# Meta keys of a head's two components side by side, one all-row product per query tile in place of two half-row ones

**Profiler page.** One profiled execution on the slowest core, in us unless ns is written; L12 is line 12 of the kernel. 1 busy time (PEld: TensorE's weight loads), 2 busy tenths in 40 slices (PEclk: granted clock), 3 DMA queues, 4 the chain that ended last, 5 costly groups with the idle time before them and its releaser, 6 DMA issues. The chain is left out here.

```text
span 1949.8 us, 37518 instructions
## 1 busy us (share of the span) xinstructions
PE 1741.2 (89%) x14474; PEld 1621.5 (83%) x14474; DVE 1143.0 (59%) x2793; ACT 886.3 (45%) x2700; POOL 405.2 (21%) x390
## 2 busy tenths in 40 slices
PE   3899999999889998978999989999998898988796
PEld 3798998999788787857988989989998787876696
DVE  6475584345457777874175845833554576767615
ACT  4434544345425665663053444452452354656603
POOL 5430221210121001020454203113103001012044
PEclk9899999999989999999999999999998899999998
DMA  7200100100110000032122001011001000003312
GB/s 248 63 26 12 55 23 27 51 25 10 34 45 6 28 10 28 17 130 94 44 95 70 23 12 55 23 32 46 28 10 52 23 9 28 30 8 106 111 62 87
DMA packets 98192, 91.89 MB, mean 47 GB/s; under 512 B 6176, under 2 KB 88336, under 8 KB 98016
## 3 DMA queue, kind: packets, MB, share of 16 engines
q1 hardware_dynamic: 98016, 89.49, 14.1%
HBM read 68.30 MB, written 21.17 MB: 46 GB/s over the span
## 5 line engine op out<-in xcount | busy, mean ns | idle before, releaser
L798 PE MATMUL psum<-w_hi,hT_hi 128*128 128x256 f32 x2400 | 704.0, 293 | 24.3 <-DVE rb L1687 13.7
L798 PE MATMUL psum<-w_hi,hT_lo 128*128 128x256 f32 x2400 | 681.8, 284 | 0.0
L798 PE MATMUL psum<-w_lo,hT_hi 128*128 128x256 f32 x2400 | 681.3, 284 | 0.0
L798 PEld LDWEIGHTS psum<-w_hi,hT_hi 128*128 128x128 f32 x2400 | 459.8, 192 | 36.0 <-DVE rb L1687 16.7
L798 PEld LDWEIGHTS psum<-w_hi,hT_lo 128*128 128x128 f32 x2400 | 459.7, 192 | 0.0
L798 PEld LDWEIGHTS psum<-w_lo,hT_hi 128*128 128x128 f32 x2400 | 459.1, 191 | 0.0
L760 POOL CAST w_hi<-w_raw 128x512 fp32r<-128x512 f32 (+1 forms) x168 | 110.2, 656 | 1377.7 <-DMA w_raw<-in_w_in 813.2
L764 POOL TENSOR_TENSOR w_lo<-w_raw,w_hi 128x512 fp32r<-128x512 f32 (+1 forms) x168 | 211.7, 1260 | 30.9 <-DVE neg_max L1827 19.4
L1826 DVE TENSOR_REDUCE row_max<-psum 128x1 f32<-128x1024 f32 x136 | 165.4, 1216 | 33.7 <-PE psum L938 33.5
L1087 PE MATMUL psum<-vg_b,aT_b 128*128 128x128 f32 (+1 forms) x1224 | 159.4, 283 | 23.3 <-ACT aT_b L1387 23.3
L1087 PEld LDWEIGHTS psum<-vg_b,aT_b 128*128 128x128 f32 (+1 forms) x1224 | 145.3, 189 | 32.2 <-ACT aT_b L1387 28.6
(11 more groups left out here) (161 smaller groups left out, 2677.8 us busy)
## 6 DMA issues: line engine op xcount, KB each, us to landing
w_raw<-in_w_in SPq DMA_DIRECT2D x104, 256.0 KB, 3.7
h_dram<-hbuf SPq DMA_DIRECT2D x16, 512.0 KB, 2.6
w_raw<-in_w_out SPq DMA_DIRECT2D x16, 512.0 KB, 4.1
hbuf<-h_dram SPq DMA_DIRECT2D x16, 512.0 KB, 5.5
qk_b<-y_dram SPq DMA_DIRECT2D x16, 512.0 KB, 3.3
y_dram<-y_stage SPq DMA_DIRECT2D x96, 64.0 KB, 1.6
w_raw<-in_w_in SPq DMA_DIRECT2D x12, 512.0 KB, 4.5
hbuf<-in_x SPq DMA_DIRECT2D x8, 512.0 KB, 7.3
```

The source lines that it names most:

```text
L798: last = nc.tensor.matmul(out_ap, lhs[a](k), rhs[b](k), start=k == 0 and a + b == 0, stop=k == KT - 1 and b == 1)
```

**Timings so far.**

- median of 3 runs: 1952.11 us (1952.1 to 1958.83)
- the profiled execution's own time: 1951.07 us
- its span: 1949.8 us
- PE busy: 1741.2 us (89%), 14474 matmuls
- DVE, ACT, POOL busy: 1143.0, 886.3, 405.2 us
- mean granted TensorE clock: 0.966 of full speed

**Computes.**

```python
def diff_attention(q, k, v, lam, key_ok):
    """q/k (B,Lp,H,2,d), v (B,Lp,H,2d); dense bidirectional, swept over 128-query blocks."""
    ...
        s = jnp.einsum('bqhcd,bkhcd->bhcqk', q_blk, k).astype(jnp.float32) * scale
        s = jnp.where(key_ok, s, NEG)
        p = jax.nn.softmax(s, axis=-1)
        a = p[:, :, 0] - lam * p[:, :, 1]
        return jnp.einsum('bhqk,bkhv->bqhv', a.astype(v.dtype), v)
```

**Change tried.** A buffer `meta_k` holds the 16 meta keys of both components side by side, high and low: 128 rows by 32 columns for each part. In rows 0 to 63 the first 16 columns are the first component's keys and the other 16 are zero; in rows 64 to 127 it is the other way round. One matmul over all 128 rows gives both components' scores of a query tile, 32 columns, in one bank: 3 matmuls per tile instead of 6.

GpSimd fills `meta_k`: it zeroes it once per layer, after group A, and copies the four 64x16 pieces for each head, in its program behind the weight split that precedes the head. The copies wait for the release of the meta tile's bank (`qkT` of `MT`), for the products of the previous head, and each for the one before it; TensorE waits for the fourth (`b_keys`). ScalarE copies both components at once, VectorE waits for one release instead of two.

```diff
--- before.py
+++ after.py
@@ -289,8 +289,8 @@
         for x in range(TILES):
             add(("unit", l, "B0", "qk", x), x % 2)
             add(("qkT", l, "B0", x), 6)
+        add(("meta", l, "B0"), 7)
         for c in range(2):
-            add(("meta", l, "B0", c), 6 + c)
             add(("s", l, "B0", 0, c), 2 + 2 * c)
         for g, nx in b_passes(l):
             for t, made, before in b_steps(l, nx):
@@ -306,8 +306,7 @@
                 add(("aT", l, g, t, 2), 6)
                 add(("o", l, g, t), 0)
                 if nx and t == n - 2:
-                    for c in range(2):
-                        add(("meta", l, nx, c), 6 + c)
+                    add(("meta", l, nx), 7)
                 if not nx and t >= Y_LAG:
                     transposed("y", l, t - Y_LAG, (7, 6))
         for t in range(n - Y_LAG, n):
@@ -500,6 +499,8 @@
     b_junk = sb(sB, "b_junk", [P, P])
     meta_s = sb(sB, "meta_s", [P, 2, 2, TILES, META])
 
+    meta_k = sb(sB, "meta_k", [P, 2, 2 * META], F32R)
+
     qk_b = sb(sB, "qk_b", [P, 2, 4, TOK], F32R)
     sB.close()
 
@@ -542,7 +543,8 @@
     a_exp = sem("a_exp")
     a_sinks = sem("a_sinks")
     a_pv = sem("a_pv")
-    b_meta = sem("b_meta")
+    b_zero = sem("b_zero")
+    b_keys = sem("b_keys")
     b_max = sem("b_max")
     b_comb = sem("b_comb")
     b_pad = sem("b_pad")
@@ -763,6 +765,26 @@
                     beside_maximum(l, head, j, 1)
                 pool.tensor_tensor(lo, raw, hi.bitcast(F32), ALU.subtract).then_inc(w_split, 1)
 
+        def zero_meta_keys(l):
+            group_end(pool, l, "A")
+            pool.memset(meta_k[:].bitcast(F32), 0.0).then_inc(b_zero, 1)
+            pool.wait_ge(b_zero, l + 1)
+
+        def meta_keys(l, g, split_last):
+
+            pool.wait_ge(w_split, W_PIECES * (CHUNK[l, *split_last] + 1))
+            if g != "B0":
+                wait_filled(pool, ("meta", l, B_HEADS[head_no(g) - 1]))
+            wait_read(pool, ("qkT", l, g, MT))
+            n = 4 * (B_HEAD[l, g] - 1)
+            for part in range(2):
+                for c in range(2):
+                    rs = slice(c * HD, (c + 1) * HD)
+                    pool.tensor_copy(meta_k[rs, part, c * META:(c + 1) * META],
+                                     qk_b[rs, slot_of(g), 2 * part + 1, cols(MT)]).then_inc(b_keys, 1)
+                    n += 1
+                    pool.wait_ge(b_keys, n)
+
         def add_ln_bias(l, tiles):
             for t in tiles:
                 pool.wait_ge(scaled, NORM[l, t])
@@ -780,6 +802,11 @@
 
                     pool.wait_ge(seg_ready, SEG[l, "C" + g[1], 1, 1])
                 split_chunk(l, g, name, BESIDE.get((g, name)))
+                if (g, name) == ("B1", "qk"):
+                    zero_meta_keys(l)
+                    meta_keys(l, "B0", (g, name))
+                if BESIDE.get((g, name)) in B_HEADS[:-1]:
+                    meta_keys(l, B_HEADS[head_no(BESIDE[g, name]) + 1], (g, name))
             if l < DEPTH - 1:
                 split_chunk(l + 1, "C0", "qf")
                 add_ln_bias(l, range(7))
@@ -1030,17 +1057,15 @@
         def meta_scores(l, g):
 
             sl = slot_of(g)
+            key = ("meta", l, g)
             wait_read(pe, ("qkT", l, g, TILES - 1))
-            keys = [("meta", l, g, c) for c in range(2)]
-            for key in keys:
-                wait_free(pe, key)
+            pe.wait_ge(b_keys, 4 * B_HEAD[l, g])
+            wait_free(pe, key)
             for t in range(q_tiles(l)):
-                last = row_product(
-                    lambda c: psum[0:rows(t), bank(keys[c]), t * META:(t + 1) * META],
-                    lambda i, c: qk_b[c * HD:(c + 1) * HD, sl, 2 * i, cols(t)],
-                    lambda i, c: qk_b[c * HD:(c + 1) * HD, sl, 2 * i + 1, cols(MT)])
-            for key, ins in zip(keys, last):
-                ins.then_inc(filled[bank(key)], 1)
+                for i, (a, b) in enumerate(((0, 0), (1, 0), (0, 1))):
+                    last = nc.tensor.matmul(psum[0:rows(t), bank(key), t * 2 * META:(t + 1) * 2 * META],
+                                            qk_b[:, sl, 2 * a, cols(t)], meta_k[:, b, :], start=i == 0, stop=i == 2)
+            last.then_inc(filled[bank(key)], 1)
 
         def pass_b(l, g, nx):
             def scores(step):
@@ -1355,14 +1380,12 @@
             head_hi(("qkT", l, g, t), l, g, "qk", qk_b[:, slot_of(g), 0:2, cols(t)])
 
         def meta_out(l, g):
-            for c in range(2):
-                key = ("meta", l, g, c)
-                n = q_tiles(l)
-                wait_filled(act, key)
-                if n == TILES:
-                    nc.scalar.copy(meta_s[0:META, slot_of(g), c, MT, :], psum[0:META, bank(key), MT * META:TILES * META])
-                nc.scalar.copy(meta_s[:, slot_of(g), c, 0:REAL, :].rearrange("p t m -> p (t m)"),
-                               psum[:, bank(key), 0:REAL * META]).then_inc(released[bank(key)], 1)
+            key = ("meta", l, g)
+            wait_filled(act, key)
+            src = psum[:, bank(key), 0:TILES * 2 * META].rearrange("p (t c m) -> p c t m", c=2, m=META)
+            if q_tiles(l) == TILES:
+                nc.scalar.copy(meta_s[0:META, slot_of(g), :, MT, :], src[0:META, :, MT, :])
+            nc.scalar.copy(meta_s[:, slot_of(g), :, 0:REAL, :], src[:, :, 0:REAL, :]).then_inc(released[bank(key)], 1)
 
         def pass_b(l, g, nx):
             def exps(step, c):
@@ -1805,8 +1828,8 @@
 
             n = q_tiles(l)
             sl = slot_of(g)
+            wait_read(dve, ("meta", l, g))
             for c in range(2):
-                wait_read(dve, ("meta", l, g, c))
                 if n == TILES:
                     then(nc.vector.tensor_reduce(meta_max[0:META, sl, c, MT:TILES], meta_s[0:META, sl, c, MT:TILES, :],
                                                  AX.X, ALU.max))
```

**Effect.** New time over old: 1.0023, so close to no change.

| | before | after |
|---|---|---|
| median of 22 executions each, run side by side | 1952.25 us | 1957.2 us |
| lowest and highest | 1948.18, 1958.83 | 1950.04, 1963.42 |
| the profiled execution's own time | 1951.07 us | 1959.22 us |
| its span | 1949.8 us | 1957.9 us |

The ratio after to before is 1.0023, with an interval of 1.0013 to 1.0032: slower by 2.5 to 6.2 us. Forecast were +3.2 us, 1955.3 us, and a range of 1950 to 1960 us. That range holds the kernel before too, so the steps say more than the number. Single executions of either kernel lie up to 13 us apart, so one profile may not be taken for the median: the two profiled executions differ by 8.1 us.

What follows compares the result with a forecast made beforehand. TensorE, busy 89% of the span in fixed order, was taken to bound the kernel. Products 0, copies and clock at B0 1.3 + 0.6 + 1.3 - 0.2, passes 0, VectorE 0.2: +3.2 us on 1952.11, 1955.3 us; range 1950 to 1960.

Steps and rivals of the forecast that it cites:

- The products: Small-product bursts of group B: an all-row product costs 0.11 us like a pair, 27 take 3.0 us; TensorE gains nothing.
- Rival 1: Small products: a full-row product costs half a pair; sum -4.4 us, 1947.7 us; decides from 0.09 us downward; chance 0.12.
- its lower bound: Small-product bursts: paced like 16-row transposes at 0.063 us each, which would make 1.7 us of 3.0.
- The copies at B0: Head of group B, both layers: four GpSimd copies lie wholly on the path, 1.3 us each time, bounds 0.7 and 2.4.
- Rival 2: GpSimd's copies are slow: at 0.8 us each, 1965 us; decides from 0.6 us a copy up; chance 0.05.
- The copies in the passes: Six places inside the passes: copies cost nothing, up to 2.4 us fitting in 2.7 us of slack.
- The clock at B0 of layer 0: Head of group B, layer 0: clock falls when it did before, slowing part of the delayed burst; +0.6 us, bounds 0 and +1.4.
- The clock at B0 of layer 1: Head of group B, layer 1: clock low before and after; +1.3 us of copies, less 0.2 given back.
- ScalarE and VectorE: Group B: a 128x256 ScalarE copy takes 0.36 us, VectorE starts 0.11 us later; +0.2 us in all, in layer 0.
- Rival 3: Low clock hits more of six bursts in the passes, 1.54 us each; three more cost 4.6 us: 1960 us; chance 0.09.

Runs made afterwards that it cites:

- The run with one component: Kernel before with only the first component's half of each small product made, its meta scores used for both; 1952.72 us in one execution.
- twelve copies: Kernel after with GpSimd's four copies per head made three times over in one chain; 1.0083 of the kernel before, 1969.73 us.
- the run with three forms: Kernel after with 64 weight columns for head B2 and 128 streamed columns for B3, B0 and B1 unchanged; 1952.57 us in one execution.
- the second run with half rows: Kernel after with half-row products put back, without copies, at each layer's B0 alone; 1.0000 of the kernel before, this second time 1.0009.
- the kernel before with filling: Kernel before with unused dummy products on TensorE around B0 (12, 4 and 34); 0.9977 of the kernel before, 1947.85 us, again 0.9979.
- that with two copies: Kernel after with two GpSimd copies per head instead of four, plus dummy products around B0 (12, 8 and 34); 0.9989 of the kernel before, 1949.16 us.
- the filled kernel after: Kernel after with dummy products on TensorE around B0, 12 ahead of the burst; 0.9982 of the kernel before, 1950.86 us.

**Why the prediction came true, step by step.**

- **The products: right.** From the first product for B2 to ScalarE's copy 27 all-row products take 737.65 - 734.71 = 2.94 us where 27 pairs took 2.96, forecast 3.0. The run with one component shows why (halves load side by side), that with 64 weight columns shows on what the pace hangs: 0.064 us a product against 0.115 with 128, in layer 1. Rival 1, decided at 0.09 us, is out. The Trainium skill (TensorE: Matmul & The Clock Gate, section "LDWEIGHTS (loading the stationary operand)") has a load's time go by its columns and not by its rows, divided by 1.2 per ns: 0.107 us for 128 and 0.053 for 64. At the full clock the runs agree with the rule's form and lie somewhat above its figures; at the low clock 128 columns took 0.217 us, twice the figure, and there the measurement decides. One reading of the prediction was wrong here: its lower bound, 0.063 us for a 16-row transpose, counted the 9 loads that touch 0.57 us. The rows give 736.97 - 736.23 = 0.74 us for 9, 0.082 each, with 128 weight columns too, so transposes run faster than products, but less so than the bound had it:

```profile
736.23 0.73 PE L1072 MATMUL psum<-ident,p_b 16*128 16x16 f32 x9
736.97 1.47 PE L1087 MATMUL psum<-vg_b,aT_b 128*16 128x128 f32 x12
```

- **The copies at B0: right in place, a little large.** Forecast 1.3 us each, bounds 0.7 and 2.4; the wait grew by 1.22 - 0.10 = 1.12 us in both layers. A copy took 0.192 us, not 0.25. Rival 2 (0.6 us and more) is out.
- **The copies in the passes: right.** Nothing, with 1.4 us of the slack left; twelve copies found its end.
- **The clock at B0 of layer 0: mis-sized in the profiled execution.** Forecast +0.6, bounds 0 and 1.4, from a clock that falls where it fell before. In the profiled execution it fell ahead of the burst, in the part of the wait that the change adds. The way from the last low part to the first row maximum grew from 6.12 to 9.53 us, by 3.41; 1.12 of that is the wait, and the rest, 2.3 us, is the clock, above the upper bound. I had taken the low period's start as fixed and only moved the burst. It isn't fixed: with the same wait the run with three forms took 8.29 us, 2.17 more than before, of which 1.05 is the clock, inside the bounds; and the second run with half rows took 8.10 us with no copy in the way. So the copies' wait is not shown to be what brings the clock down early, and what the clock adds on average at this place stays open.
- **The clock at B0 of layer 1: too favourable.** Forecast 1.3 - 0.2 = 1.1, measured 1.53: 1.12 of wait and 0.4 more. Most of the 0.4 is that in the profiled execution of the kernel before the clock fell 0.3 us into the burst; in the two runs with half rows at B0 it fell at its start, and against their 8.20 and 8.22 us the way grew by some 1.24 us. The 0.2 that was to come back did not.
- **ScalarE and VectorE: right.** A copy of 256 columns takes 0.365 us (forecast 0.36). For B2, VectorE's first meta maximum comes 3.31 us after the burst's start before, 735.19 - 731.88, and 3.41 after (a row at 738.12).
- **Rival 3, the clock against the bursts in the passes,** came about in the profiled execution and all but cancelled itself: burst and scores for B1 and B2 of layer 0 took about 5.8 and 5.7 us where they had taken 4.87 and 4.42, those for B1 and B3 of layer 1 about 4.4 where they had taken 5.75 and 4.96. Its price per place, 1.54 us, was too high: rows 2 have some of the burst at the low clock too. The score group alone takes 2.93 us at the low clock and 1.66 at the full one, 1.27 apart.
- **Rival 1's price** doesn't follow from its own pace: 24 products at the low clock would save 24 x 2 x (0.11 - 0.063) = 2.3 us, not 2.5, and 24 at the full clock 1.1 us, so that of the wait of 1.51 only 1.1 could go. That makes -3.7 us, not -4.4, and changes nothing in the outcome.
- **The sum.** +3.2 forecast, +2.5 to +6.2 measured. The mechanism stands: the products gain nothing and the copies' wait at B0, 2.24 us in all, is lost. By the two profiled executions the copies were 0.4 too high in all and the clock about 2 too low; that these went against each other is in part luck. By the table of five executions the clock's part is smaller, and too uncertain to be checked against the forecast.

What stays open is how the profile's 4.70 us between the groups B are shared between this one execution and the change.

**What to carry to other kernels.**

Before two half-row products are joined into one, look whether they load side by side: if so, the second is free already, and joining them saves instructions but no time. A short chain on another engine that feeds TensorE at a place where nothing is buffered costs its length. TensorE's clock can cost as much again there, but it falls at another instant in each execution, with the wait and without: profile each kernel more than once before a difference in the clock is put down to the change, and let the range hold the case that it falls before the burst. Where idle time there can't be taken away, harmless products in it are worth a try: here, ahead of the burst, 0.2% of the time.

**What the runs showed of the hardware.**

- The pace of small 4-byte products followed the columns of the weight load: in layer 1 0.115 us for 128 (32 streamed), 0.117 (128 streamed), 0.064 for 64; at the low clock 0.217 for 128 (24 products in 5.20 us). Transposes of 16 rows with 128 weight columns ran at 0.082.
- GpSimd copies 64x16 in 0.192 us and 64x32 in 0.207 (two in 0.47 with a gap), so that of these copies the number counts more than the size.
- The granted clock fell in bursts of small products even with TensorE busy through them (0.91, then 0.52 in the kernel before with filling; 0.93, then 0.50 in that with two copies), while in the profiled execution of the filled kernel after it stayed at 1.00 through both B0. With the same 1.66 us of idle time ahead of the burst of layer 0 it fell in the wait in one execution (0.60 over 566.7 to 568) and in the burst in another (1.00 over 563.4 to 565). Executions of one kernel differ by 10 us and more.
